# Depthwise-convolution taps 1024 wide and re-spread over the units, q, k and v kept in natural token order, one factor moved by a unit

## What was changed

Three things. The convolution step becomes one instruction 1024 wide over two adjoining PSUM banks, which waits for the step before it; steps are dealt out over units 5 to 43 in proportion to a count of what else VectorE does there. q, k and v are written in natural token order: for q, TensorE's moving operand is read in permuted order and the factor is a permuted copy made by ScalarE; scores read keys as 12 runs of 32, v is loaded by 16 transfers where it was 4, and the attention output is stored by 8 transfers where it was 2. The second block's factor is spread before unit 7, not before unit 6, and ScalarE takes it after a weight split.

```diff
-    ps_c = [banks[:, 5], banks[:, 6]]
-    conv_at = [slice(0, 512), slice(512, TOK)]
+    ps_c = banks[:, 5:7].rearrange("p a c -> p (a c)")
...
-    tap_plan = [[] for _ in kinds]
-    cc, s, rest = 0, 0, 0
-    for u, kd in enumerate(kinds):
-        for _ in range(4):
-            if cc < 4 and u + 1 >= CONV_IN[cc] and u >= rest:
-                tap_plan[u].append((cc, s))
...
+    FIRST_TAP, LAST_TAP = 5, Y0 - 3
+    STEPS = 4 * (TAPS + 1)
+    beside = {"tanh_u": 1, "u": 2, "copy": 2, "v": 0, "gate": 1}
+    room = [16 - 2 * beside[kd] if FIRST_TAP <= u <= LAST_TAP else 0 for u, kd in enumerate(kinds)]
+    tap_plan, done = [], 0
+    for u in range(U):
+        due = -(-STEPS * sum(room[:u + 1]) // sum(room))
+        tap_plan.append([(n // (TAPS + 1), n % (TAPS + 1)) for n in range(done, due)])
+        done = due
...
-            for i in range(2):
-                at, out = conv_at[i], ps_c[i]
-                if base:
-                    dve.wait_ge(taps, base + i - 1)
...
+            if base:
+                dve.wait_ge(taps, base)
...
+                dve.scalar_tensor_tensor(ps_c, ubuf[:, cc, s:TOK + s], wconv[:, cc, s:s + 1], ps_c, ALU.mult, ALU.add).then_inc(taps, 1)
...
-            early = [x for x in steps[:2] if steps[0][1]] if kd == "u" else steps if kd == "copy" else []
+            early = steps[:1] if kd == "copy" else []
...
+def by_query_tile(ap):
+
+    return ap.rearrange("p (r m c) -> p m r c", m=4, r=8)
...
+                    if name == "q":
+                        tokens, out = by_query_tile(tokens), out.rearrange("p (m r c) -> p m r c", m=4, r=8)
+                    mm = pe.matmul(out, w_at(g, name, a, k * HALF + c * P, P), tokens, start=i == 0, stop=i == 3 * KC - 1)
...
-                act.activation(by_tile(n, dst), from_rows(n, ps[:, bank(u)]), ACT.Copy,
+                act.activation(dst, ps[:, bank(u)], ACT.Copy,
...
-            parts = [(slice(None), slice(None), i) for i in range(4)] if n == "q" else [(slice(None), i) for i in range(2)]
-            for at in parts:
-                low = dve.scalar_tensor_tensor(dst[at], src[at], SCALE[n], high[at], ALU.mult, ALU.subtract)
-            low.then_inc(ev_dve, 1)
+            dve.scalar_tensor_tensor(stage[:, sl], ps[:, bank(u)], SCALE[n], stage_hi[:, hi_slot[u] % 4].bitcast(F32),
+                                     ALU.mult, ALU.subtract).then_inc(ev_dve, 1)
...
+            if u == UPN:
+                for b in range(NB):
+                    act.copy(Rq[:, b].rearrange("p (m r c) -> p m r c", m=4, r=8), by_query_tile(R[:, b])).then_inc(rows_r, 1)
...
-            if u == 6:
+            if u == 7:
                 spread_rows(1)
...
+def keys_of(K, b, cb):
+
+    return K.rearrange("p (r c) -> p r c", c=GRID)[:, 4 * b:4 * (b + NA_K), W0[cb]:W0[cb] + 32]
...
+def values_of(g, w, b, cols):
+
+    return g.v.rearrange("(b r c) d -> b r c d", b=NBLK, r=4)[b, :, W0[w]:W0[w] + 32, cols]
...
                 for w in range(4):
-                    sp.dma_start(vraw[:, NBLK * w:NBLK * (w + 1), cols],
-                                 g.v.rearrange("c r b d -> (c r) b d")[4 * W0[w]:4 * W0[w] + P, :, hp * P:(hp + 1) * P][:, :, cols]).then_inc(v_in, 16)
+                    for b in range(NBLK):
+                        sp.dma_start(vraw[:, NBLK * w + b, first:P],
+                                     values_of(g, w, b, slice(hp * P + first, (hp + 1) * P))).then_inc(v_in, 16)
...
                 for b in range(NB):
-                    sp.dma_start(g.attn.rearrange("(b r m c) d -> b c r m d", b=NB, r=8, m=4)[b, :, :, :, hp * P:(hp + 1) * P],
-                                 out[:, hp % 2, 4 * b:4 * b + 4]).then_inc(attn_out[hp % 2], 16)
+                    for m in range(4):
+                        sp.dma_start(g.attn.rearrange("(b r m c) d -> b m r c d", b=NB, r=8, m=4)[b, m, :, :, hp * P:(hp + 1) * P],
+                                     out[:, hp % 2, 4 * b + m]).then_inc(attn_out[hp % 2], 16)
```

More of the change, by code:

```diff
@@ L98, in dram @@
         self.k = d("k_parts", 2, HALF, TOK)
-        self.v = d("v_by_window", GRID, 4, NBLK, HALF)
+        self.v = d("values", TOK, HALF)
         self.gate_a = d("gate_a", TOK, HALF)
@@ L239, in project @@
                     c, b = order[j]
-                    mm = pe.matmul(psum[:, bank(u)], w_at(g, name, a, k * HALF + c * P, P),
-                                   g.XT[m][:, k, b * 512:(b + 1) * 512], start=i == 0, stop=i == 3 * KC - 1)
+                    tokens, out = g.XT[m][:, k, b * 512:(b + 1) * 512], psum[:, bank(u)]
+                    if name == "q":
+                        tokens, out = by_query_tile(tokens), out.rearrange("p (m r c) -> p m r c", m=4, r=8)
+                    mm = pe.matmul(out, w_at(g, name, a, k * HALF + c * P, P), tokens, start=i == 0, stop=i == 3 * KC - 1)
                 else:
@@ L278, in in_even @@
     ones = rscale.sb("ie_ones", [P, P], F32R)
+    Rq = g.region(OP_ROWS + 16384 + 4096).sb("ie_rq", [P, NB, HALF])
     first_raw = lambda k: g.raw[:, k // 2, k % 2 * HALF:(k % 2 + 1) * HALF] if k < 4 else g.early[:, (k - 4) * HALF:(k - 3) * HALF]
@@ L300, in in_even @@
     cln_in, conv_t = g.sem("ie_cln_in"), g.sem("ie_conv_t")
-    CONVOLVED = 2 * 4 * (TAPS + 1)
+    CONVOLVED = 4 * (TAPS + 1)
     stats, pooled, yrow, y_tanhed, urow, cln_ready, mixed = [
@@ L330, in in_even @@
     CONV_IN = [6, 8, 12, 16]
-    tap_plan = [[] for _ in kinds]
-    cc, s, rest = 0, 0, 0
-    for u, kd in enumerate(kinds):
-        for _ in range(4):
-            if cc < 4 and u + 1 >= CONV_IN[cc] and u >= rest:
-                tap_plan[u].append((cc, s))
-                s += 1
-                if s > TAPS:
-                    cc, s, rest = cc + 1, 0, u + 1
+    FIRST_TAP, LAST_TAP = 5, Y0 - 3
[7 more added lines that the diff above has]
+        done = due
     def hi_out(s, u):
-        return sum(32 if kinds[v] == "v" else 16 for v in range(u) if hi_slot[v] is not None and hi_slot[v] % 4 == s)
+        return sum(16 for v in range(u) if hi_slot[v] is not None and hi_slot[v] % 4 == s)
     def lo_out(s, u):
@@ L368, in dest @@
         return tiles_of(g.gate_a if n == "ga" else g.gate_b, j)
[L370 to L382, removed]
     @g.block("in_even").sync
@@ L422, in _ @@
                 sp.wait_ge(ev_act, by_act[u + 1])
-                for i in range(2):
-                    sp.dma_start(g.v[:, 2 * j % 4 + i, j // 2, :],
-                                 stage_hi[i * GRID:(i + 1) * GRID, hi_slot[u] % 4].bitcast(F32)).then_inc(hi_stored[hi_slot[u] % 4], 16)
+                sp.dma_start(tiles_of(g.v, j), stage_hi[:, hi_slot[u] % 4].bitcast(F32)).then_inc(hi_stored[hi_slot[u] % 4], 16)
             if u == Y0 - 4:
@@ L508, in spread_r @@
             act.copy(R[:, b], ps_n[:, b]).then_inc(rows_r, 1)
+            if b:
+                act.wait_ge(rows_r, 2)
         for k in range(KC):
@@ L519, in _ @@
             if u == 4:
-                spread_r(1)
[L521 to L527, removed]
+                act.wait_ge(h_lo, NB * KC)
+            if i >= 1 and j == 1:
+                act.wait_ge(mm_done, UPN * i)
+            for q in ({4: (0, 1), 5: (2,), 6: (3,)} if i == 0 else {1: (0,), 2: (1,), 3: (2,), 4: (3,)}).get(j, ()):
+                if i + 1 < len(names):
+                    high_quarter(g, act, QBASE[i + 1] + q)
+            if u == 4:
+                spread_r(1)
+            if u == UPN:
+                for b in range(NB):
+                    act.copy(Rq[:, b].rearrange("p (m r c) -> p m r c", m=4, r=8), by_query_tile(R[:, b])).then_inc(rows_r, 1)
             if kd == "u":
@@ L593, in scaled @@
             dve.wait_ge(mm_done, u + 1)
-            dve.tensor_tensor(ps[:, bank(u)], ps[:, bank(u)], R[:, block_of(u)], ALU.mult).then_inc(rescaled, 1)
+            if u == 2 * UPN:
+                dve.wait_ge(rows_r, 4)
+            factor = Rq if names[u // UPN] == "q" else R
+            dve.tensor_tensor(ps[:, bank(u)], ps[:, bank(u)], factor[:, block_of(u)], ALU.mult).then_inc(rescaled, 1)
         for k in range(KC):
@@ L630, in conv_step @@
         def conv_step(cc, s):
-            base = 2 * ((TAPS + 1) * cc + s)
+            base = (TAPS + 1) * cc + s
             if s == 0:
@@ L636, in conv_step @@
                     dve.wait_ge(padded, len(PADS))
-            for i in range(2):
-                at, out = conv_at[i], ps_c[i]
-                if base:
-                    dve.wait_ge(taps, base + i - 1)
[L641 to L647, removed]
+            if base:
+                dve.wait_ge(taps, base)
+            if s == 0:
+                dve.tensor_scalar(ps_c, ubuf[:, cc, 0:TOK], wconv[:, cc, 0:1], None, ALU.mult).then_inc(taps, 1)
+            elif s < TAPS:
+                dve.scalar_tensor_tensor(ps_c, ubuf[:, cc, s:TOK + s], wconv[:, cc, s:s + 1], ps_c, ALU.mult, ALU.add).then_inc(taps, 1)
+            else:
+                dve.tensor_scalar(ubuf[:, cc, 0:TOK], ps_c, 0.5, wconv[:, cc, TAPS:TAPS + 1], ALU.mult, ALU.add).then_inc(taps, 1)
```

(51 more changed lines are left out.)

## The program it belongs to

```python
def _even_mixer(h, w_in, rpb, dw_w, dw_b, cln_g, cln_b, w_out):
    z = h @ w_in                                   # 1024 -> 7 x 512
    q, k, v, g_a, u_a, u_b, g_b = _split(z, EVEN_SPLITS)
    a_out = _neighbourhood_attention(q, k, v, rpb) * silu(g_a)   # 8 heads of 64; tokens on a grid 64 wide
    u = u_a * sigmoid(u_b)
    u = depthwise_conv(u, dw_w, width=31) + dw_b   # over tokens, 512 channels
    u = silu(_layernorm(u, cln_g, cln_b)) * silu(g_b)
    return concatenate([a_out, u]) @ w_out
```

## Baseline

| | |
|---|---|
| time, median of 3 | 914.04 us (913.83 to 934.87) |
| profiled execution | 916.38 us, span 914.6 us on core 3, the slowest |
| spans of the cores | 894.7 (core 6) to 914.6 us (core 3) |
| mean granted clock, cores 0 to 3 / 4 to 7 (median) | 0.954 / 0.983 |
| busy, core 3 | PE 95%, PEld 81%, DVE 62%, ACT 37%, POOL 45% |
| DVE taps, L644 | 240 instructions, 161.0 us busy, mean 769 ns |

### Profiler output for the unedited kernel

The page is one execution under the profiler, slowest core; times in us unless marked ns, Lnnn a source line. Parts: engine busy times, 40 slices in busy tenths (PEclk is TensorE's granted clock), DMA queues, the critical chain, the costliest instruction groups (busy, mean ns, idle before and its releaser), DMA issues.

```text
span 914.6 us, 12223 instructions; the slowest of 8 cores (894.7 to 914.6 us)
## 1 busy us (share of the span) xinstructions
PE 870.1 (95%) x4572; PEld 736.9 (81%) x4572; DVE 565.2 (62%) x1075; ACT 342.0 (37%) x671; POOL 412.6 (45%) x281
## 2 busy tenths in 40 slices
PE   6989999999999998999999999998999989899897
PEld 5868888888888887999877888886888978788675
DVE  4579999999942886778621265325556565654432
ACT  4632012131324235888533223213334354734241
POOL 0043022041204445888836776432212873495871
PEclk9878888888999999999899999999899999999999
DMA  8821104252455253787665597645332542235341
GB/s 242 269 92 56 38 25 137 73 150 77 124 161 167 72 196 109 239 253 217 186 209 188 175 284 226 190 150 151 126 120 102 146 135 77 71 93 184 95 145 52
DMA packets 63188, 132.67 MB, mean 145 GB/s; under 512 B 10713, under 2 KB 23641, under 8 KB 63001
## 3 DMA queue, kind: packets, MB, share of 16 engines
q1 hardware_dynamic: 62553, 130.18, 47.1%
q0 software_dynamic: 576, 1.70, 0.8%
HBM read 97.98 MB, written 32.31 MB: 142 GB/s over the span
## 4 chain that ended last, share of the span: by engine, by line
PE 65%; DMA 10%; POOL 7%; DVE 6%; ACT 4%; SPq 4%; issue 4%; ACTq 0%; DVEq 0%; POOLq 0%
PE ie_ps L240 17%; PE ie_ps L243 15%; PE od_ps L2336 8%; PE gt_ps L1738 8%; PE op_ps L1476 3%; DMA w_raw<-wall 3%; DMA op_orl<-o_half 2%; PE gt_ps_kv L1774 2%; PE gt_ps_p L1754 2%; PE na_ps_pv L1049 2%; DMA na_v_raw<-v_by_window 1%; DMA ie_x<-x 1%; PE od_ps L2346 1%; POOL w_lo_part L173 1%; DMA w_lo_part<-q_parts 1%
## 5 line engine op out<-in xcount | busy, mean ns | idle before, releaser
L187 POOL TENSOR_TENSOR w_lo_part<-w_raw,w_hi_part 128x1024 fp32r<-128x1024 f32 x36 | 86.0, 2396 | 194.9 <-ACT w_hi_part L180 194.7
L644 DVE SCALAR_TENSOR_TENSOR ie_ps<-ie_u,ie_wconv,ie_ps 128x512 f32<-128x512 f32 x240 | 161.0, 769 | 0.0
L171 POOL TENSOR_TENSOR w_hi_part<-w_raw,zero 128x1024 fp32r<-128x1024 f32 x36 | 69.8, 1939 | 59.4 <-PE od_ps L2336 37.9
L240 PE MATMUL ie_ps<-rows_hi,w_hi_part 128*128 128x512 f32 x224 | 95.1, 424 | 0.0
L240 PE MATMUL ie_ps<-rows_lo,w_hi_part 128*128 128x512 f32 x224 | 94.8, 423 | 0.0
L240 PE MATMUL ie_ps<-rows_hi,w_lo_part 128*128 128x512 f32 x224 | 94.7, 423 | 0.0
L173 POOL TENSOR_TENSOR w_lo_part<-w_raw,w_hi_part 128x1024 fp32r<-128x1024 f32 x36 | 89.9, 2498 | 2.8
L243 PE MATMUL ie_ps<-w_hi_part,rows_hi 128*128 128x512 f32 x192 | 78.3, 408 | 0.0
L243 PE MATMUL ie_ps<-w_hi_part,rows_lo 128*128 128x512 f32 x192 | 77.6, 404 | 0.0
L243 PE MATMUL ie_ps<-w_lo_part,rows_hi 128*128 128x512 f32 x192 | 77.5, 404 | 0.0
L180 ACT CAST w_hi_part<-w_raw 128x1024 fp32r<-128x1024 f32 x40 | 41.8, 1050 | 82.7 <-DMA w_raw<-wall 70.5
(11 more groups left out here) (322 smaller groups left out, 2208.6 us busy)
## 6 DMA issues: line engine op xcount, KB each, us to landing
w_raw<-wall SPq DMA_DIRECT2D x72, 512.0 KB, 4.3
w_flat<-x_fm SPq DMA_DIRECT2D x16, 256.0 KB, 10.9
ie_x<-x SPq DMA_DIRECT2D x8, 512.0 KB, 12.8
w_hi_part<-k_parts SPq DMA_DIRECT2D x8, 512.0 KB, 8.9
w_hi_part<-q_parts SPq DMA_DIRECT2D x8, 512.0 KB, 9.1
op_in<-x SPq DMA_DIRECT2D x8, 512.0 KB, 5.4
x<-op_in SPq DMA_DIRECT2D x8, 512.0 KB, 3.9
gt_x<-x SPq DMA_DIRECT2D x16, 256.0 KB, 4.6
```

The costliest lines, as they stand in the source:

```text
L171: pool.tensor_tensor(hi, raw, g.zero[:, 0:1].broadcast_to([P, QCOLS]), ALU.add).then_inc(g.w_hi, 1)
L187: pool.tensor_tensor(g.W[1][:, slot, off:off + QCOLS], g.raw[:, n % 2, :], g.W[0][:, slot, off:off + QCOLS].bitcast(F32), ALU.subtract).th ...
L240: mm = pe.matmul(psum[:, bank(u)], w_at(g, name, a, k * HALF + c * P, P), g.XT[m][:, k, b * 512:(b + 1) * 512], start=i == 0, stop=i == 3 ...
L644: dve.scalar_tensor_tensor(out, ubuf[:, cc, at.start + s:at.stop + s], wconv[:, cc, s:s + 1], out, ALU.mult, ALU.add).then_inc(taps, 1)
```

## A guess before measuring

TensorE was taken to bound the changed stage on core 3, the slowest, at a granted clock of 0.81. Sum: 914 plus 2 us of added issues minus 2 us, with shorter evictions giving back, is 914 us; range 899 to 927.

## Measured

The edit cost 1.9% of the run time.

The changed kernel is slower: ratio to the kernel before 1.0194, 95% interval 1.0147 to 1.0242. The execution profiled took 932.41 us; the median of four of the kernel before is 913.93 us. The 1.9% lies just under 2%, and the interval reaches to both sides of it. The median of all four runs of the changed kernel, 942.26 us, holds runs in which one die was disturbed; the ratio leaves them out. The predicted range was 899 to 927 us.

A forecast was written before the change was run, and what follows sets the result against it.

The forecast's parts named there:

- Most is hidden behind TensorE; I put 2 us of it on the path.: Attention stage, core 3: added issues cost about 8 us per v load and 4 us per store on SyncE, 2 us showing.
- Core 3, the slowest before, gains nothing from the freed VectorE, if its clock stays low for as long.: Changed stage, core 3: TensorE is busy throughout at clock 0.81, 264 ns a matmul, so less VectorE work saves nothing.
- The fear on the slow side: Projections: the clock is tied to the taps, which last some 50 us longer, costing 7 us.
- VectorE at about 5.4 us a unit, waits of perhaps 10 us gone on cores at the full clock.: Cores like 6: 1.3 us steps, about 3.3 a unit, bring VectorE to TensorE's 5.46 us; they end 20 us ahead anyway.
- The slow side: Whole kernel: clock tied to taps 7 us, q's broken-up reads, issues surfacing by 9 us; about 933 us, chance 0.11.

## Review

### Why the prediction was wrong

The forecast was no change: 914 us, from 899 to 927. The changed kernel came out slower by 1.9% (interval 1.5 to 2.4%); the execution profiled took 932.41 us.

**Main cause.** v in natural token order is loaded by 16 transfers a pair of heads where it was 4, and issuing them takes SyncE 12.1 us instead of 3.0. That time lies in the loop that paces the attention stage: issue v, let it land, 13.8 us of GpSimd, issue again. The loop went from 23.5 to 30.7 us, three times 7.2 = 22 us, and the first load, of half the bytes, brought 4 us more; the stage grew by 25 us, and the projections gave 10 of them back. TensorE's waits at the weighting matmuls went from 1.1 to 19.3 us. Shown two ways: with v back in 4 transfers and all the rest of the change kept the kernel took 903.65 us, 0.9935 of the kernel before on its chip, where the whole change took 921.0 us, 1.013 of the kernel before on another; and the kernel before, with nothing but that load cut into 32, took 969.31 us against 908.8. The order of q, k and v without the new taps took 932.02 us against 906.9, so the taps have no part in the loss.

**The step that failed.** "Most is hidden behind TensorE; I put 2 us of it on the path." The added issues were counted well (about 8 us a load was forecast, 9 measured); their place was wrong. The step took a busy TensorE for slack on SyncE's queue. But the chain that ended last, on core 3 of the kernel before, already ran through SyncE's issues of v, the landing and GpSimd's splits for the first two rounds of this stage, from 355.80 to 394.05 us (start us, length us, what):

```profile
357.74 5.41 DMA na_v_raw<-v_by_window
...
365.20 2.39 POOL na_v L993
...
367.61 0.54 SPq L939
...
369.51 7.56 DMA na_v_raw<-v_by_window
...
388.67 2.40 POOL na_v L993
...
391.09 0.54 SPq L939
```

TensorE was busy 88.9 us of this stage, 22.2 us a pair of heads, against 23.5 us of the loop: a loop in which SyncE waits for GpSimd and GpSimd for SyncE's transfers left nothing to hide several more us in. The landing did get shorter, from 6.6 to 4.8 us, so 7.2 of the 9.1 added us showed. The prices were off too: an issue isn't one price. Sixteen took 7.6 us in the old layout and 12.1 us in natural order, and the store's six more issues took 4 to 6.5 us where 4 were forecast, but these didn't set the loop: the store stands between two loads, while GpSimd waits or splits.

**Core 3, the slowest before, gains nothing from the freed VectorE, if its clock stays low for as long.** The condition didn't hold. In the profile before, four cores ran their projections at a granted clock of 0.81, between the two levels of 1.2 and 2.4 GHz, until about 220 us; in the profile after it was two other cores, until about 177 us. On a third chip the changed kernel stood at 1.00 from 60 to 260 us on its slowest core. So the slowest core reached the weighting matmuls at 349 instead of 359 us, partly for its clock. The fear on the slow side, that taps spread wider hold the clock down, isn't borne out: on core 7 of the changed kernel the clock rose at 177 us with the taps running on to 277 us. They ended 10 to 22 us later than before, not 50. What sets the low clock in one execution and not in the other stays open.

**VectorE at about 5.4 us a unit, waits of perhaps 10 us gone on cores at the full clock.** Right: the step was put at 1.3 us and took 1.286, VectorE is busy 19.40 of 20 us on a core at the full clock, or 5.3 us of a unit of 5.46, 9.7 us of TensorE's waits for VectorE went, and the new taps alone brought 907 down to 898 us. I should have let this count for the kernel's time: where every core has the full clock in the projections, as on the other two chips, such a core is the slowest.

**The slow side** named q's broken-up reads, a low clock through the projections (7 us) and issues that surface by 9 us, for 933 us. That the time came near it is luck: the issues surfaced by 25 us, the projections gave 10 back, the low clock there was shorter and not longer, and q's reads cost 2.5 us. In the attention stage the clock did fall, as a mean from 0.95 on core 3 to 0.84 on core 7, and TensorE was busy 97.4 us where it had been 88.9. But GpSimd's splits waited for v's transfers and not for TensorE, and the stretch behind the last head's split took 18 us in both, so this lies within the waits and isn't added to them. The chance of slower by over 2% that I gave, 0.11, was too low for 9 us added to a loop that the chain ran through.

The Trainium skill (DMA: Bandwidth & Descriptors, section "Anatomy of one DMA — SWDGE (gpsimd) path") puts the dispatch of a transfer from GpSimd at about 50 ns and sees the fixed cost in completion, not in setup. This case has the other path: for transfers issued by SyncE its traces show 0.48 us each for 16 in the old layout and 0.75 us in natural order, and that setup time was the loss.

### What to carry to other kernels

Before a load is cut into more transfers, find who frees its buffer and whether the issuing queue waits for that: if issue, landing, the work on the buffer and the next issue form a ring with one buffer, half or more of the added issue time is paid each round, however busy TensorE looks: here 2.4 of 4.7, 7.2 of 9.1 and 14.4 of 18.1 us, for 16 transfers in the old layout, 16 in natural order and 32. Multiply the measured issue time by the number of transfers and compare the ring's sum (23.5 us before) with the time that TensorE takes for the same round (22.2 us). And judge a layout by the transfers it costs the reader as well as by the instructions it saves the writer: here the taps' part alone gave 1.4% (interval 0.5 to 2.3), and the layout took 2.6% (2.0 to 3.3).

### What the runs showed of the hardware

The price of an issue on SyncE varied by more than half with the form of v's transfers, and didn't fall with their size: 0.48 us (64 KB, 128 rows evenly spaced), 0.75 us (64 KB, four groups of 32 rows), 0.66 us (32 KB, 64 rows), beside 0.63 to 0.74 us (256 KB, 128 rows of four pieces, core 3 of the kernel before). Whether shape or a filling queue makes the difference isn't settled; in natural order the first load of the stage, of half the bytes, needed 0.57 us each, and the first load of the kernel with 32 transfers 0.67 us each.

q's matmuls are slower when they read tokens in runs of 16. These are their durations in 106 to 140 us at the full clock, in the changed kernel (core 3) and then with the new taps but the old order (core 2):

```profile
L248 PE MATMUL ie_ps<-rows_hi,w_hi_part x48: 395/402/411, 105.9 to 139.7; 128*128 128x512 f32 x48
```

```profile
L240 PE MATMUL ie_ps<-rows_hi,w_hi_part x51: 389/389/389, 105.7 to 139.7; 128*128 128x512 f32 x51
```

From 100 to 180 us TensorE gets through 345 matmuls in place of 356: 11 x 227 ns = 2.5 us. At the clock of 0.81 nothing is seen of it, 154 in 40 us either way. The Trainium skill (SBUF — State Buffer, section "Door 1: The DMA port swizzle") says that consecutive accesses to the same 16-byte line run at full bandwidth, and that each access that crosses to a new line pays a penalty. A run of 16 float32 values fills four such lines, as an unbroken read does, so by my reading of that the runs would cost nothing extra. The measured 402 against 389 ns decides: they are not quite free.
